# Hybrid attention and 32-expert layer: two transfers split, the routing chain reordered, x added in PSUM

### What does this kernel compute?

```
h = rmsnorm(x, ln1_g)
proj = h @ w_in                          # 1024 x 5896
o_a = dilated window attention (12 heads, 3 patterns mixed by their softmax denominators)
o_b = forgetting attention (8 heads)
merged = sigmoid(g_A) * (o_a @ w_branch_a) + sigmoid(g_B) * (o_b @ w_branch_b)
x = x + merged @ w_out
h2 = rmsnorm(x, ln2_g)
logits = h2 @ w_router + b_router        # 32 experts
top_v, top_i = top_k(logits, 4);  gate = softmax(top_v)
for each expert e, for its tokens:
    g, u = split(h2[tok] @ w_gate_up[e] + b_gate_up[e])      # 1024 x 2048
    g = min(g, 7);  u = clip(u, -7, 7)
    y[tok] += gate * (((u + 1) * g * sigmoid(1.702 * g)) @ w_down[e] + b_down[e])
out = x + y
```

### What does the change do?

The first input chunk comes in two transfers, each of half of its rows; ScalarE rounds the first half ahead of the activations, and the first product is taken in halves. The merged rows mT move from `reg_n` to `reg_t`, so that `hn_hi` (in `reg_n`) can be written earlier and `hn_lo` (in `reg_t`) must wait for them. The two parts are made in halves, `low_part(1)` after `position(1)` and `pick_first(1)`. The first gather takes its last part, the low part of the second block, at the end (`gather_first`), and its third and fourth round stand after c = 0 and c = 1 of the first expert. Filler matmuls (`keep_warm`) are fewer. In the last expert the c = 3 chunk comes in two transfers, the scatter of the expert before stands after c = 0, and x1 is added to the PSUM banks by identity matmuls after c = 1 and c = 2; at the end VectorE and ScalarE copy two banks each.

```diff
-        mT = reg_n[:, :].rearrange("p (k s) -> p k s", k=KB)
+        mT = reg_t[:, :].rearrange("p (k s) -> p k s", k=KB)
...
             for n, (c0, w, _) in enumerate(IN_CHUNKS):
+                if n == 0:
+                    sp.dma_start(dst[:, 0:KB // 2, :], src[:, 0:KB // 2, :]).then_inc(w0_head, 16)
+                    sp.dma_start(dst[:, KB // 2:KB, :], src[:, KB // 2:KB, :]).then_inc(landed[home(n)[0]], 16)
...
-                expert_load(sp, e, 3, False)
+                expert_load(sp, e, 3, False, parts)
...
+            round_chunk(0, slice(0, KB // 2))
             for i in range(4):
                 ...
                 act.activation(hT_hi[q], hT[q], ACT.Copy).then_inc(hT_hi_ok, 1)
-            round_chunk(0, slice(0, KB // 2))
             round_chunk(1)
...
-                if i == TT:
-                    act.wait_ge(rstd2, 1)
-                    act.wait_ge(sq2, 2 * TT - 1)
-                    act.activation(by_k(hn_hi, 0), x_by_k(0), ACT.Copy, scale=stat[:, 3, 0:1]).then_inc(hn_ok, 1)
                 if n:
                     act.wait_ge(norm2, 2 * t + 2)
                     act.activation(stat[:, 2, t:t + 1], stat[:, 1, t:t + 1], ACT.Sqrt).then_inc(std2, 1)
-            act.wait_ge(rstd2, TT)
-            act.activation(by_k(hn_hi, 1), x_by_k(1), ACT.Copy, scale=stat[:, 3, 1:2]).then_inc(hn_ok, 1)
+                    act.wait_ge(rstd2, t + 1)
+                    for ks in KHALF:
+                        act.activation(by_k(hn_hi, t)[:, ks, :], x_by_k(t)[:, ks, :], ACT.Copy,
+                                       scale=stat[:, 3, t:t + 1]).then_inc(hn_ok, 1)
...
             choose(0)
-            low_part(0)
+            dve.wait_ge(x1T_ps, 2 * TT - 1)
+            low_part(0, 0)
+            low_part(0, 1)
             add_x1(3)
...
-            low_part(1)
             position(1)
             pick_first(1)
             dve.wait_ge(tot_ps, 1)
             dve.tensor_reduce(cmax[:, :], bank(5)[:, 0:NE], AX_X, ALU.max).then_inc(cnt_ok, 1)
+            low_part(1, 0)
+            gathered(0, (0,))
+            low_part(1, 1)
...
-            for i in range(2 * TT):
-                dve.wait_ge(scat[i], last_group * GROUP + GROUP)
-                t, n = i // 2, i % 2
-                xs = xres[:, t, n * BANK:(n + 1) * BANK]
-                dve.tensor_tensor(xs, bank(i), xs, ALU.add).then_inc(fin, 1)
+            for t in range(TT):
+                dve.wait_ge(scat[2 * t], last_group * GROUP + GROUP)
+                dve.tensor_copy(xres[:, t, 0:BANK], bank(2 * t)).then_inc(fin, 1)
...
-            keep_warm(12)
-            pe.wait_ge(hT_hi_ok, 4)
+            keep_warm(4)
...
+            route(1, range(0, KB // 2))
             turn_x1(2 * TT - 1)
-            route(1)
-            keep_warm(11)
+            route(1, range(KB // 2, KB))
+            keep_warm(5)
...
+            def gather_first(rounds):
+                parts = [(0, hn_hi), (0, hn_lo), (1, hn_hi), (1, hn_lo)]
+                for late in (False, True):
+                    for r in rounds:
+                        if r >= 2 and not late:
+                            pe.wait_ge((xg_dve, xg_act)[r % 2], 1)
+                        if late:
+                            pe.wait_ge(hn_lo_ok, 2 * TT - 1 + r // 2)
+                        for k in (2 * r, 2 * r + 1):
+                            for tt, part in parts[3:] if late else parts[:3]:
+                                last = pe.matmul(bank((6, 7)[r % 2])[:, (k % 2) * GW:(k % 2 + 1) * GW],
+                                                 part[:, tt, k * P:(k + 1) * P], pick[:, tt, :],
+                                                 start=(tt == 0 and part is hn_hi and k % 2 == 0), stop=late,
+                                                 skip_group_check=True)
...
+            def add_x1(tt):
+                for n in range(2):
+                    pe.matmul(bank(2 * tt + n), ident[:, :], xres[:, tt, n * BANK:(n + 1) * BANK], start=False, stop=False,
+                              skip_group_check=True)
...
                 for c in range(4):
-                    if first and c < 2:
-                        gather(g, (c + 2,), 7)
+                    if first and c in (1, 2):
+                        gather_first((c + 1,))
+                    by_row = halved and c == 3
+                    if by_row:
+                        pe.wait_ge(landed_row, 2 * g + 2)
...
+                    for w, rows in [(w, (k,)) for k in ks for w in range(2)] if by_row else [(w, ks) for w in range(2)]:
...
+                    if halved and c == 0:
+                        scatter(g * GROUP + u, (u + 1) % 2)
+                    if halved and c in (1, 2):
+                        add_x1(c - 1)
...
-            pe.wait_ge(hn_lo_ok, TT)
             pe.wait_ge(pick_half, TT)
-            gather(0, (0, 1), 7)
+            pe.wait_ge(hn_ok, 2 * TT)
+            gather_first((0, 1))
```

More of the change, by code:

```diff
@@ L203, in build @@
         hn_lo = hT_hi_f[:, :].rearrange("p (t d) -> p t d", t=TT)
+        KHALF = (slice(0, KB // 2), slice(KB // 2, KB))
         def by_k(x, t):
@@ L218, in build @@
         qkT = reg_b[:, :].rearrange("p (k s) -> p k s", k=QKW // P)
-        mT = reg_n[:, :].rearrange("p (k s) -> p k s", k=KB)
-        junk = reg_t[:, :].rearrange("p (t d) -> p t d", t=TT)
+        mT = reg_t[:, :].rearrange("p (k s) -> p k s", k=KB)
+        junk = reg_r[:, D + BANK:2 * D]
         bgu = reg_r_r[:, 0:D]
@@ L320, in build @@
         landed = [sem(f"landed{i}") for i in range(RING + EXTRA)]
-        landed_half = sem("landed_half")
+        landed_half, landed_row = sem("landed_half"), sem("landed_row")
         used = sem("used")
         x_in = [sem(f"x_in{t}") for t in range(TT)]
-        w0_tail = sem("w0_tail")
+        w0_head, w0_tail = sem("w0_head"), sem("w0_tail")
         g1_in, rel_op_in, small_in = sem("g1_in"), sem("rel_op_in"), sem("small_in")
@@ L361, in build @@
         scat = [sem(f"scat{i}") for i in range(2 * TT)]
-        fin, stored = sem("fin"), sem("stored")
+        fin, fin_act, stored = sem("fin"), sem("fin_act"), sem("stored")
         n_pre = NIN + 4
@@ L407, in expert_load @@
                 src = a["w_gate_up"][0][bass.ds(e, 1)].rearrange("o (p k) c -> p (o k) c", k=KB)[:, 2 * c:2 * c + 2, :]
-                eng.dma_start(slot.rearrange("p (k c) -> p k c", k=2), src).then_inc(done, 16)
+                dst = slot.rearrange("p (k c) -> p k c", k=2)
+                if parts == 1:
+                    eng.dma_start(dst, src).then_inc(done, 16)
+                else:
+                    eng.dma_start(dst[:, 0:1, :], src[:, 0:1, :]).then_inc(landed_row, 16)
+                    eng.dma_start(dst[:, 1:2, :], src[:, 1:2, :]).then_inc(done, 16)
             else:
@@ L440, in _ @@
                     in_chunk_read(sp, n - PAIR)
-                sp.dma_start(chunk_of(ring[home(n)[0]], n),
-                             w_in.rearrange("(p k) c -> p k c", k=KB)[:, :, c0:c0 + w]).then_inc(landed[home(n)[0]], 16)
+                dst, src = chunk_of(ring[home(n)[0]], n), w_in.rearrange("(p k) c -> p k c", k=KB)[:, :, c0:c0 + w]
+                if n == 0:
+                    sp.dma_start(dst[:, 0:KB // 2, :], src[:, 0:KB // 2, :]).then_inc(w0_head, 16)
+                    sp.dma_start(dst[:, KB // 2:KB, :], src[:, KB // 2:KB, :]).then_inc(landed[home(n)[0]], 16)
+                else:
+                    sp.dma_start(dst, src).then_inc(landed[home(n)[0]], 16)
                 if n == PAIR - 1:
@@ L524, in _ @@
             for t in range(TT):
-                sp.wait_ge(fin, 2 * t + 1)
+                sp.wait_ge(fin, t + 1)
                 sp.dma_start(out[0, t * P:(t + 1) * P, 0:BANK], xres[:, t, 0:BANK]).then_inc(stored, 16)
@@ L636, in _, with round_chunk @@
             act.activation(stat[:, 2, :], stat[:, 1, :], ACT.Sqrt).then_inc(std1, 1)
+            def round_chunk(c, ks=slice(0, KB)):
+                if c >= PAIR:
+                    in_chunk_read(act, c - PAIR)
+                s, count = home(c)
+                if c:
+                    act.wait_ge(landed[s], count)
+                else:
+                    act.wait_ge(w0_head, 16)
+                act.activation(chunk_of(ring_r[rounded(c)], c)[:, ks, :], chunk_of(ring[s], c)[:, ks, :],
+                               ACT.Copy).then_inc(w_hi, 1)
+            round_chunk(0, slice(0, KB // 2))
             for i in range(4):
@@ L724, in _ @@
             act.dma_start(bdown[0:NE, :], a["b_down"][0]).then_inc(ebias_in, 16)
+            act.wait_ge(bgu_ok, 1)
             for i in range(2 * TT):
@@ L728, in _ @@
                 act.wait_ge(x1_ok, i + 1)
+                if i:
+                    act.wait_ge(sq2, i)
                 hs = slice(n * BANK, (n + 1) * BANK)
-                act.activation(junk[:, t, hs], xres[:, t, hs], ACT.Square,
+                act.activation(junk, xres[:, t, hs], ACT.Square,
                                accum_out=ssq[:, t, n:n + 1]).then_inc(sq2, 1)
```

(114 more changed lines are left out.)

### Where does the old version spend its time?

One profiled execution on the slowest core, in us unless ns is written; L12 is line 12 of the kernel. 1 busy time (PEld: TensorE's weight loads), 2 busy tenths in 40 slices (PEclk: granted clock), 3 DMA queues, 4 the chain that ended last, 5 costly groups with the idle time before them and its releaser, 6 DMA issues.

```text
span 1187.1 us, 13235 instructions
## 1 busy us (share of the span) xinstructions
PE 1094.7 (92%) x5309; PEld 527.3 (44%) x5309; DVE 242.4 (20%) x412; ACT 189.7 (16%) x353; POOL 112.8 (10%) x209
## 2 busy tenths in 40 slices
PE   8999999999999988998898889989999998889887
PEld 7788898663334332432343324323433432233222
DVE  6548643151001010100110101101110100010001
ACT  5334444031101000100010001000110110010000
POOL 2110000200110001000100010001000110100000
PEclk9999899998999999999999999999999999999999
DMA  8635135958999999999999999999999999999996
GB/s 280 243 117 204 72 114 215 392 224 292 422 428 427 428 428 427 428 429 428 430 427 430 427 430 427 431 426 431 426 424 430 428 430 427 430 428 428 427 428 273
DMA packets 47695, 440.24 MB, mean 371 GB/s; under 512 B 5952, under 2 KB 8592, under 8 KB 22960
## 3 DMA queue, kind: packets, MB, share of 16 engines
q1 hardware_dynamic: 46864, 438.61, 88.8%
q10 hardware_dynamic: 800, 1.18, 0.3%
HBM read 438.71 MB, written 1.07 MB: 370 GB/s over the span
## 4 chain that ended last, share of the span: by engine, by line
PE 49%; DMA 37%; ACT 1%; issue 1%; DVE 0%; SPq 0%; DVEq 0%
DMA ring<-in_w_gate_up 37%; PE ps L1485 23%; PE ps L1510 8%; PE ps L1226 3%; PE ps L1444 3%; PE ps L1519 2%; PE ps L1397 2%; PE ps L1362 2%; PE ps L1321 1%; PE ps L1296 1%; PE ps L1458 1%; PE ps L1472 1%; PE ps L1308 1%; PE ps L1452 0%; PE ps L1166 0%
## 5 line engine op out<-in xcount | busy, mean ns | idle before, releaser
L1510 PE MATMUL ps<-ring,reg_r 128*64 128x512 f32 x1024 | 226.8, 594 | 9.6 <-ACT reg_r L774 9.6
L1485 PE MATMUL ps<-ring,reg_b 128*64 128x512 f32 x768 | 185.5, 632 | 48.9 <-DMA ring<-in_w_gate_up 48.9
L1125 DVE TENSOR_SCALAR reg_r<-ps 128x512 f32<-128x512 f32 x32 | 22.1, 692 | 757.8 <-PE ps L1485 757.8
L1510 PEld LDWEIGHTS ps<-ring,reg_r 128*64 128x64 f32 x1024 | 83.6, 137 | 130.6 <-issue 125.5
L1485 PEld LDWEIGHTS ps<-ring,reg_b 128*64 128x64 f32 x768 | 56.2, 145 | 173.9 <-issue 106.7
L1485 PE MATMUL ps<-ring,reg_a 128*64 128x512 f32 x512 | 114.1, 596 | 2.9 <-DMA ring<-in_w_gate_up 2.9
L769 ACT ACTIVATE reg_r<-reg_r 128x512 f32<-128x512 f32 x32 | 20.2, 630 | 477.3 <-DVE reg_r L1125 477.3
L602 POOL TENSOR_TENSOR vals_r<-halves,vals 128x128 fp32r<-128x128 f32 x31 | 12.4, 401 | 771.0 <-PE ps L1452 771.0
L1485 PEld LDWEIGHTS ps<-ring,reg_a 128*64 128x64 f32 x512 | 35.1, 137 | 72.7 <-issue 67.0
L1485 PE MATMUL ps<-reg_a,reg_b 128*64 128x512 f32 x256 | 57.8, 594 | 4.4 <-DMA reg_a<-in_w_gate_up 4.4
L1485 PE MATMUL ps<-gates,reg_a 128*64 128x512 f32 x256 | 57.8, 593 | 3.8 <-DMA gates<-in_w_gate_up 3.8
(11 more groups left out here) (214 smaller groups left out, 987.5 us busy)
## 6 DMA issues: line engine op xcount, KB each, us to landing
ring<-in_w_gate_up SPq DMA_DIRECT2D x80, 2048.0 KB, 23.8
ring<-in_w_down SPq DMA_DIRECT2D x63, 2048.0 KB, 21.7
reg_b<-in_w_gate_up SPq DMA_DIRECT2D x16, 2048.0 KB, 23.7
gates<-in_w_gate_up SPq DMA_DIRECT2D x16, 2048.0 KB, 25.6
reg_a<-in_w_gate_up SPq DMA_DIRECT2D x16, 2048.0 KB, 27.3
ring<-in_w_in SPq DMA_DIRECT2D x11, 2048.0 KB, 8.6
ring<-in_w_out SPq DMA_DIRECT2D x2, 2048.0 KB, 10.5
xres<-in_x SPq DMA_DIRECT2D x4, 512.0 KB, 12.5
```

Of the source, the lines that this page charges most:

```text
L1125: dve.tensor_scalar(glu_g, bank(4), LIMIT, None, ALU.min).then_inc(g_ok, 1)
L1485: mm = pe.matmul(bank(4 + w)[n * SLOTS:(n + 1) * SLOTS, :], xT[k // 4][:, k % 4, u * SLOTS:(u + 1) * SLOTS], slot[:, at_c:at_c + BANK], st ...
L1510: last = pe.matmul(bank(6)[n * SLOTS:(n + 1) * SLOTS, :], midT[:, b, j, :], slot[:, b * D + n * BANK:b * D + (n + 1) * BANK], start=(j == ...
```

### What were the times without the change?

| | |
|---|---|
| median of 3 runs | 1187.91 us |
| the profiled execution | 1188.84 us |
| its span in the profile | 1187.1 us, mean granted TensorE clock 0.982 |
| TensorE (PE) busy | 1094.7 us, 92% |
| VectorE (DVE), ScalarE (ACT), GpSimd (POOL) busy | 242.4, 189.7, 112.8 us |
| DMA | 440.24 MB, mean 371 GB/s |
| DMA, 190 to 200 us and 240 to 250 us | 0 and 137 GB/s |
| DMA, 260 to 270 us | 161 GB/s |
| DMA, 300 to 1150 us | 428 GB/s |
| granted clock, 250 to 260 us and 280 to 290 us | 0.84 and 0.66 |

### What did the forecast say?

From 300 us on the kernel was taken to be bound by its weight stream at 428 GB/s. Gains of 1.5 (front), 3 (routing) and 0.6 us (tail), about 5 us, gave 1182.6 us, range 1179 to 1187.

### Faster or slower?

Change in run time: +0.56%.

The changed kernel takes 1192.87 us (median of 15 runs, 1190.22 to 1199.22), the kernel before 1187.91 us (1183.49 to 1189.25). The ratio is 1.0056, 95% interval [1.0041, 1.007]: slower by about half a per cent. The ratio is not that of the two medians, which would be 1.0042; it lies near that of the means (1193.98 and 1187.17 us). No run of either kernel was lengthened by a disturbance.

A forecast was written before the change was run, and what follows sets the result against it.

The forecast's parts named there:

- Two identity sums of about 0.95 us each: Last expert's tail: sums after c = 1 and c = 2, priced at half the 1.92 us scatter, fill TensorE until the last chunk.
- So little is won there: Tail: splitting the last gate/up chunk gains little, since TensorE is filled until about the time that chunk lands anyway.
- Two final copies on each of two engines save 0.5 to 1 us: End of the tail: these copies replace four sums of 0.65 us each, saving 0.5 to 1 us.
- The release of expert 0's slots comes about 3 us earlier: First expert: shorter routing, less one more gather round of 1.1 us, restarts the weight stream about 3 us earlier.
- the 4 of the forecast: Routing chain: with the low parts of both blocks out of it, the first chunk starts some 4 us earlier.
- About 1.5 us is kept: Front: first product near 12 us instead of 14.16; after the third pass's wait about 1.5 us remains and carries on.
- The rival: First products or first expert: fewer fillers halve TensorE's clock, slots release later, 1191 us; slower by over 0.5% had chance 0.07.
- The sum: Whole kernel: front 1.5, routing 3 and tail 0.6 give about 5 us, or 1182.6 us.

### Why was the prediction wrong?

The forecast was 1182.6 us, 5 us faster; measured were 1192.87 us, 5 us slower (ratio 1.0056).

**The main cause of the loss is the tail of the last expert; a second fault, in the first expert, ate the gain that should have paid for it.** The span grew by 5.5 us (1187.1 to 1192.6), 3.9 of them in the tail and 1.6 between the first expert and the last. With the whole tail put back, and all else as changed, the kernel took 1188.79 us, 1.0006 of the time before [0.9987, 1.0024]. With the changed tail kept and the gates of the first expert turned ahead of c = 3 again, it took 1188.12 us, 0.9998 [0.9982, 1.0014]. Each repair alone brings back about the whole loss; no run has both. From the last expert's first chunk to the first store the changed kernel takes 34.81 us and the one before 30.91. Three things make up the 3.9 us:

- 1.8 us: c = 3 comes late. The stream delivers the last gate/up chunks about 4.9 us apart, and TensorE needs 3.58 us for one, from start to start. The change put a scatter (1.92 us) and two identity sums (1.92 and 1.91 us) into these pauses: 3 x 3.58 + 1.92 + 1.92 + 1.91 = 16.49 us, and that is when c = 3 starts after c = 0, against 14.68 us before.
- 0.4 us net: the down pass behind it starts 2.24 us late in all. Taking the two rows of c = 3 in turn finishes the gate half 0.8 us before the chunk's end (before, 1.7), which costs the activations 0.9 us; the scatter, which used to stand in their way, gives 0.4 us back.
- 1.7 us: the scatter used to fill the wait for the activations. Without it TensorE is idle for 2.12 us, its granted clock falls to the lower of its two levels, and the last down pass takes 8.78 us and not 7.09. With 8 filler matmuls in that pause the pass took 7.09 us; with the scatter alone put back, 7.09 us as well, and the kernel 1190.52 us (ratio 1.003, against 1.0056).

The Trainium skill, "TensorE: Matmul & The Clock Gate", Part 1, says that the default state is throttled and that activity releases the throttle; the windows agree (granted clock 0.50 from 1178 to 1180 us, in the down pass behind the pause, and 1.00 in the same 2 us of the kernel in which 18 filler matmuls had filled the pause).

**"Two identity sums of about 0.95 us each", estimated from half the scatter: the step that failed first.** With them TensorE was to be busy just until the last chunk landed. At that price the fill is 3 x 3.58 + 1.92 + 1.90 = 14.56 us, in time for the chunk at 14.68. They took 1.92 and 1.91 us, and c = 3 came 1.8 us late. The scatter does four matmuls of 64 rows in 1.92 us, two at a time on halves of the array; the identity sum does two matmuls that each need all 128 rows, one after the other. Half the instructions was not half the time. The Trainium skill, "TensorEngine Tiling (Array Packing)", Overview, gives up to two times the throughput where the contracted dimension is 64 or less; the trace agrees (1.92 us for four such matmuls, 1.91 us for two full ones). Without the sums the kernel took 1189.59 us (ratio 1.0015), and the stretch to the first store was 3.2 us shorter.

**"So little is won there" for the split chunk.** With the sums at their true length nobody waited for the transfer, and nothing was won. Without them the fourth chunk started 13.27 us after the first and not 14.68, so the split is worth something when the pauses are left alone. And I did not ask what the scatter had been covering where it stood: the sum has no term for the pause and the clock behind it, 1.7 us.

**"Two final copies on each of two engines save 0.5 to 1 us."** The last copy did come 0.8 us sooner relative to the first, but the first store can go no earlier for it, and the end lies 4.5 us behind the first store in the kernel before and 4.55 in the changed one. Nothing was saved.

**"The release of expert 0's slots comes about 3 us earlier."** The chain to the first expert did get shorter, by 2.4 us and not by the 4 of the forecast: its first chunk starts at 263.27 us instead of 265.64, and c = 3 at 280.07 instead of 282.84. It even ran at full clock, 3.65 us, where the kernel before had needed 5.96 (granted clock 0.50 from 284 to 286 us), so it ended 5.1 us earlier. But the slot was released at 294.79 us against 294.86. I took the release to follow c = 3 and did not look at ScalarE's order of work. The change turns the gates of the first expert (TensorE transposes them, ScalarE copies them) behind c = 3 and no longer ahead of it; ScalarE must copy them before it loads the sigmoid's table (1.28 us), so TensorE stood idle for 4.03 us, and the clock fell there too (0.50, and again 8.78 us for 7.09). All six traces with the gates turned late show the idle 4.03 us, and a down pass of 8.57 to 8.78 us behind it. With the gates turned ahead of c = 3 the idle time was 1.35 us, the pass took 7.09 us, and the slot was released 27.1 us after the first chunk, against 31.5 in the changed kernel and 29.2 in the one before. That is 2.1 us less than before on top of the 2.4 of the chain: more than the 3 us of the forecast. The kernel's median fell by 4.75 us, and its ratio by 0.0058, so the reading of the stream was right: what is won at the release arrives at the end.

**"About 1.5 us is kept" in the front.** The first product started 2.4 us earlier, as forecast (11.75 us). But the third pass over the chunk waited for VectorE's low part of the weights, the small product behind it for the mask's transfer, and the lead was 0.9 us there, 0.5 at 53 us and 0.4 at 200 us. That step failed too, by 1.1 us. Other kernels with the same front reached that point between 197.6 and 200.7 us, so one trace of each kernel cannot size so small a lead; what took the part behind the mask's product is open.

**The rival.** A fall of the clock in the first expert was named as the way to the other side, blamed on fewer fillers and priced at 1191 us. The clock did fall there and in the last expert, each time after a pause that a moved piece of work had opened. The way to the other side was right in kind; that its 1191 us come near the measured time is luck, as the reason was not the one shown: with fewer fillers c = 3 of the first expert ran at full clock in five of the seven kernels that have them, and took 5.35 us in the other two, against 5.96 us before.

**The sum.** Its terms add up to 5.1 us, which gives 1182.8 us and not 1182.6. And the 4 us that the first chunk was to start earlier seem to hold some of the front's 1.5 us already, which then stands in the sum twice. Neither changes the outcome.

**What is open.** Between the release of that slot and the last expert's first chunk the changed kernel lost 1.6 us. It does not look like chance: the stretch took 856.83 us before and 857.03 us with the gates turned early, and 858.25 to 858.45 us in all six kernels that turn them late. Their windows show a dip in the transfers where the order of the loads is switched (275 GB/s from 870 to 875 us in the changed kernel, 295 to 341 in a window of the others, 410 before, and nothing below 403 with the gates early). So it belongs to the late gates, as far as one kernel without them can show; how they make it is not shown.

### What carries over to other kernels?

Before work is moved into a pause, ask what it was covering where it stood: a pause that opens on TensorE costs its length and, here, another 1.1 to 1.7 us of lower clock behind it. Price a matmul by the part of the array that it uses, not by counting instructions of a neighbour. When TensorE's order changes, read the in-order queue of the engine that serves it: one copy that comes later can hold a table load and everything behind that.

### What did the runs show of the hardware?

- Four stores of 256 KB on two queues ended 4.5 us after the first was issued (4.45 to 4.61 in all eight traces), whether the four issues were spread over 2.1 us (1182.60 to 1184.73) or 1.4 us (1188.05 to 1189.45).
- A filler matmul of 128 x 128 in fp32 is recorded as two instructions and took 0.24 to 0.26 us at full clock (18 in 4.29 us, 8 in 2.05 us).
- An idle 2.12 us on TensorE was followed by 1.1 to 1.7 us of extra time in the next pass (8.16 and 8.78 us against 7.09), and an idle 4.03 us by 1.5 to 1.7 us (8.57 to 8.78).
- Four fp32 matmuls of 64 rows, 512 columns each, took as long as two of 128 rows (1.92 us).
